# Order of TensorE's work in the first two experts of a mixture-of-experts step

**Trace summary.** How to read it: one execution, slowest core, us unless ns; L and a number is a source line. 1 busy time by engine, 2 the same in 40 slices (tenths; PEclk the granted TensorE clock), 3 DMA queues, 4 the chain that set the end, 5 groups by cost and what they waited for, 6 DMA issues and landing times.

```text
span 1183.1 us, 14703 instructions
## 1 busy us (share of the span) xinstructions
PE 1141.3 (96%) x5743; PEld 548.6 (46%) x5743; DVE 404.0 (34%) x707; ACT 305.9 (26%) x499; POOL 39.7 (3%) x96
## 2 busy tenths in 40 slices
PE   7999999999999999999999999999989999999896
PEld 5889799883333333333333333333333333333232
DVE  5455684633231313232333222222222231313135
ACT  6762543442111111112111111111111111111124
POOL 2004300000000000000000000000000000000000
PEclk9999999999999999999999999999999999999998
DMA  9940545778999999999999999999999999999994
GB/s 358 339 202 1 233 156 201 289 293 366 410 427 429 428 429 429 427 430 427 428 430 428 427 431 428 427 430 427 428 430 426 429 429 428 428 428 428 428 426 191
DMA packets 35794, 444.53 MB, mean 376 GB/s; under 512 B 4180, under 2 KB 4756, under 8 KB 8112
## 3 DMA queue, kind: packets, MB, share of 16 engines
q1 hardware_dynamic: 28432, 352.60, 71.4%
q10 hardware_dynamic: 6192, 88.10, 17.6%
q0 software_dynamic: 1136, 3.36, 0.7%
HBM read 440.31 MB, written 3.73 MB: 375 GB/s over the span
## 4 chain that ended last, share of the span: by engine, by line
PE 88%; DMA 8%; ACT 1%; DVE 1%; another core or an unknown queue 1%; SPq 0%; issue 0%; DVEq 0%; ACTq 0%
PE ps L479 34%; PE ps L493 17%; PE ps L338 15%; DMA regionA<-in_w_up 7%; PE ps L448 6%; PE ps L486 2%; PE ps L500 2%; PE ps L501 2%; PE ps L462 2%; PE ps L471 1%; ACT roundedA L329 1%; PE ps L1956 1%; PE ps L1968 1%; PE ps L1762 1%; PE ps L468 1%
## 5 line engine op out<-in xcount | busy, mean ns | idle before, releaser
L479 PE MATMUL ps<-regionA,regionP 128*64 128x512 f32 x1024 | 227.4, 598 | 13.1 <-DMA regionA<-in_w_up 13.0
L479 PE MATMUL ps<-regionB,regionP 128*64 128x512 f32 x1024 | 233.8, 598 | 6.0 <-DMA regionB<-in_w_up 4.8
L493 PE MATMUL ps<-regionD,regionP 128*64 128x512 f32 x992 | 224.8, 595 | 0.0
L860 DVE TENSOR_TENSOR regionP<-ps,regionP 128x512 f32<-128x512 f32 (+1 forms) x33 | 22.3, 676 | 388.2 <-PE ps L462 375.9
L479 PEld LDWEIGHTS ps<-regionA,regionP 128*64 128x64 f32 x1024 | 72.3, 137 | 155.8 <-issue 134.6
L479 PEld LDWEIGHTS ps<-regionB,regionP 128*64 128x64 f32 x1024 | 68.0, 136 | 134.9 <-issue 125.8
L493 PEld LDWEIGHTS ps<-regionD,regionP 128*64 128x64 f32 x992 | 68.5, 137 | 129.1 <-issue 128.6
L854 DVE SCALAR_TENSOR_TENSOR roundedP<-regionP,roundedP 64x512 fp32r<-64x512 f32 x62 | 43.8, 746 | 158.0 <-ACT roundedP L692 158.0
L720 ACT ACTIVATE regionP<-ps 128x512 f32<-128x512 f32 x31 | 18.5, 597 | 291.6 <-PE ps L448 291.6
L897 DVE TENSOR_TENSOR regionP<-ps,regionP 128x1024 f32<-128x1024 f32 (+1 forms) x48 | 58.5, 1220 | 94.0 <-PE ps L501 87.1
L448 PE MATMUL ps<-regionP 128*64 128x512 f32 x372 | 85.2, 592 | 0.0
(11 more groups left out here) (317 smaller groups left out, 1148.6 us busy)
## 6 DMA issues: line engine op xcount, KB each, us to landing
regionB<-in_w_up SPq DMA_DIRECT2D x64, 2048.0 KB, 32.9
regionA<-in_w_up SPq DMA_DIRECT2D x64, 2048.0 KB, 33.5
regionD<-in_w_down ACTq DMA_DIRECT2D x42, 2048.0 KB, 14.3
regionD<-in_w_down SPq DMA_DIRECT2D x20, 2048.0 KB, 21.4
regionD<-in_w_mv SPq DMA_DIRECT2D x4, 1024.0 KB, 20.5
regionD<-in_w_out SPq DMA_DIRECT2D x4, 1024.0 KB, 8.0
regionD<-in_w_mq SPq DMA_DIRECT2D x4, 1024.0 KB, 4.8
regionB<-in_w_mk SPq DMA_DIRECT2D x4, 512.0 KB, 8.2
```

The lines of the kernel that those rows point to most:

```text
L479: ins = pe.matmul(ps[64 * half:64 * half + 64, n_, :], XTe[:, k % 4, k // 4, :], w[:, k, 1024 * half + 512 * n_:1024 * half + 512 * n_ + 512],
L493: ins = pe.matmul(ps[64 * n_:64 * n_ + 64, at_bank, :], rows[:, k, :], w[:, k, 512 * n_:512 * n_ + 512], start=(k == 0), stop=(k == KT - 1))
```

**Timings so far.**

| what | value |
|---|---|
| time, median of 3 (lowest, highest) | 1184.15 us (1184.11, 1184.74) |
| the profiled execution: its own time, its span | 1185.0 us, 1183.1 us |
| mean granted TensorE clock, share of full | 0.994 |
| PE (TensorE matmul) busy | 1141.3 us, 96% |
| DVE (VectorE), ACT (ScalarE) busy | 404.0 us (34%), 305.9 us (26%) |
| moved by DMA | 444.53 MB, mean 376 GB/s |
| L479, up product from A / from B, busy | 227.4 / 233.8 us |
| L479, idle before, from A / from B | 13.1 us / 6.0 us, mostly for `in_w_up` by DMA |
| quarter load of A / of B, issue to landing, median | 33.5 us / 32.9 us |

**Computes.**

```python
logits = t @ w_router + b_router
top_v, top_i = lax.top_k(logits, TOP_K)          # 4 of 32
gates = softmax(top_v)
for each expert and its block of tokens xb:      # xb = t[tk]
    uu  = xb @ w_up[eid] + b_up[eid]             # 1024 -> 2048
    glu = minimum(uu[:, :1024], 7.0)
    lin = clip(uu[:, 1024:], -7.0, 7.0)
    act = glu * sigmoid(1.702 * glu) * (lin + 1.0)
    yb  = act @ w_down[eid] + b_down[eid]        # 1024 -> 1024
    out[tk] += yb * wt
```

**Change tried.** Expert 0's third quarter now runs ahead of expert 1's gather. Its fourth quarter is split in its two channels, 6 and 7, with the turn of expert 1's gathered rows between them. `gates_turn` and the first pair's `slots_turn` run right behind channel 7, ahead of expert 1's first quarter, where before they ran behind that quarter and expert 0's `turn`. The first pair's slots are turned in PSUM bank 6 instead of 7, and ScalarE reads them there.

```diff
--- before.py
+++ after.py
@@ -549,22 +549,24 @@
                 up(0, 0, 0, 0)
                 pe.wait_ge(S("tokens_in"), 1)
                 up(0, 0, 0, 1)
+                up(0, 0, 0, 2)
                 pe.wait_ge(S("slots"), 1)
                 pe.wait_ge(S("moe_zero"), 4)
                 gather(pe, 7, 1).then_inc(S("gathered"), 1)
-                up(0, 0, 0, 2)
+                pe.wait_ge(S("upA_in3"), 16)
+                up_product(pe, upA, 6, 1)
                 pe.wait_ge(S("gather_read"), 2)
                 gather_turn(pe, 7).then_inc(S("gather_turned"), 1)
-                up(0, 0, 0, 3)
+                up_product(pe, upA, 7, 1).then_inc(S("up_done"), 1)
+                gates_turn()
+                pe.wait_ge(S("Gm"), 3)
+                slots_turn(pe, 6, 0, 2).then_inc(S("slots_turned"), 1)
 
             def expert_1():
                 pe.wait_ge(S("tokens_in"), 2)
                 pe.wait_ge(S("up_read"), 1)
                 up(1, 1, 0, 0)
                 turn(0)
-                gates_turn()
-                pe.wait_ge(S("Gm"), 3)
-                slots_turn(pe, 7, 0, 2).then_inc(S("slots_turned"), 1)
                 for c_ in range(1, 4):
                     up(1, 1, 0, c_)
                     if c_ == 1:
@@ -670,15 +672,15 @@
                             combine(pe, i, 4 - 2 * i).then_inc(S("combine"), 1)
 
         def moe_act(act):
-            def slots_read(pair, upper, last=False):
+            def slots_read(pair, upper, last=False, at_bank=7):
 
                 for half in range(2):
                     col = NT + (upper if half else 0)
-                    act.activation(gate_col[64 * half:64 * half + 64, :], ps[64 * half:64 * half + 64, 7, col:col + 1],
+                    act.activation(gate_col[64 * half:64 * half + 64, :], ps[64 * half:64 * half + 64, at_bank, col:col + 1],
                                    ACT.Copy).then_inc(S("gate_col"), 1)
                 if last:
-                    act.activation(gate_low, ps[64:128, 7, NT + 1:NT + 2], ACT.Copy).then_inc(S("gate_low"), 1)
-                act.activation(GT[:, :], ps[:, 7, 0:NT], ACT.Copy).then_inc(S("slots_read"), 1)
+                    act.activation(gate_low, ps[64:128, at_bank, NT + 1:NT + 2], ACT.Copy).then_inc(S("gate_low"), 1)
+                act.activation(GT[:, :], ps[:, at_bank, 0:NT], ACT.Copy).then_inc(S("slots_read"), 1)
                 act.wait_ge(S("gate_col"), pair * 2 + 2)
 
             def rows_read(n, h, copied):
@@ -708,7 +710,7 @@
                     act.wait_ge(S("slots_turned"), pair + 1)
                     if not second:
                         act.wait_ge(S("combine"), pair * 3 + 3)
-                    slots_read(pair, 1, last)
+                    slots_read(pair, 1, last, 6 if second else 7)
                 if first:
                     act.wait_ge(S("bdown_in"), 48)
                     act.activation(bias_stack[0:64], Y[0:64, :], ACT.Copy).then_inc(S("bias_high"), 1)
```

**Estimate beforehand.** The prediction took TensorE's row at the joint of experts 0 and 1, then the weight stream, to bound the kernel. D's first reload 1.1 us earlier gave 1184.15 - 1.1 = 1183.1 us, range 1181.7 to 1184.8 us.

**Effect.** About level: a run takes 0.12% more time than it did.

The changed kernel took 1186.24 us in the median of 20 runs (1183.43 to 1187.86), the kernel before 1184.14 us (1182.94 to 1185.38, 20 runs). The ratio is 1.0012 with an interval of 1.0006 to 1.0017: slower by a little, inside the 0.2% band of no change, but clear of noise. The traced execution took 1183.43 us (span 1181.6 us), the lowest of the 20, while that of the kernel before took 1185.0 us, 0.9 us over its median. The two traces therefore show what the change does to the order of the work, but not the loss: between them the changed kernel is the faster one.

A forecast was written before the change was run, and what follows sets the result against it.

The forecast's parts named there:

- TensorE's idle 1.23 us ahead of expert 1: Joint of experts 0 and 1: the 1.9 us of turning gates and slots covers it; first quarter some 0.7 us later.
- All that follows its turn comes 1.1 to 1.2 us earlier: TensorE's work after the turn in expert 1 comes 1.1 to 1.2 us earlier; D's first reload is issued 1.1 us ahead.
- The earlier load fills the dip at 279 us: Weight stream at 279 to 282 us (344 GB/s): A's third load, one gather (2.77 us) earlier, should recover 0.6 us.
- Both bounds: TensorE at the joint and the later weight stream: both give about the same gain, 1.1 us off 1184.15 us.
- The way to a slower kernel: Expert 1's first quarter, 0.7 us later, reloads B late into a dry queue; the dip stays to the end: 1184.9 us.

**Why the prediction was wrong.**

**The main cause.** The loss comes from the early reload of A's third quarter in a kernel in which TensorE meets a new wait for VectorE. With the changed order of TensorE kept and only that one reload held back by 2.6 us, to where it was issued before, the kernel took 1184.33 us instead of 1186.24 us (1185.28 us in a second set); held back by about 5 us it took 1183.57 us, 1.8 us under the changed kernel in the mean (1.3 to 2.3). The kernel before took 1184.14 us. The new wait without the early reload cost nothing (1184.28 us with only the turns of gates and slots moved). The early reload without the new wait gave 1184.83 us with expert 0's quarters alone reordered, 0.7 us over before in the mean (0.1 to 1.3), and holding the reload there took off 0.4 us (-0.3 to 1.1), which does not decide. With the new wait removed from the changed kernel, the early reload cost nothing either (1183.58 us). Most of the loss needs both.

**TensorE's idle 1.23 us ahead of expert 1 would be covered.** Right. The turns of gates and slots now stand there, and expert 1's first quarter starts 0.6 us later, counted from expert 0's start; 0.7 us was forecast.

**"All that follows its turn comes 1.1 to 1.2 us earlier", and with it the issue of D's first reload, 1.1 us.** This is the step that failed, and it was the only term of the sum (1184.15 - 1.1 us). The second quarter of expert 1 did start 1.2 us earlier (288.14 for 289.50 us, from an expert 0 that started 0.2 us earlier). But the bias product behind it needs the low part of the gates from VectorE, and VectorE computes it behind expert 0's clamped product and the next slots. That chain begins with expert 0's turned rows, which come 0.6 us later, not earlier. TensorE waited 1.49 us for it, and the first reload of D went out 0.4 us later than before instead of 1.1 us earlier. The prediction followed one engine's queue and did not follow the semaphore that the next product waits for. With the bias term computed ahead of the clamped product the wait was gone, D's reload went out 1.17 us earlier than before, and the kernel took 1183.58 us, 1.7 us under the changed kernel in the mean (0.9 to 2.4) and inside the range that was forecast.

**The earlier load fills the dip at 279 us, worth 0.6 us.** This failed too. The load was issued 2.6 us earlier and the dip was filled (410 for 344 GB/s), but that gained nothing, and in the changed kernel it cost time. The loads behind it still wait for TensorE's releases, so the idle time came back at 297 to 312 us, where the rate fell to 393, 388, 393, 412 and 289 GB/s (421, 404, 415, 429 and 322 before).

**Both bounds follow TensorE's release of D, so 1.1 us earlier there is 1.1 us at the end.** Not borne out as a rule. With only the turns of gates and slots moved, D's reload went out 0.4 us later and the time did not change (1184.28 us). With the bias term ahead as well it went out 1.17 us earlier than before and the time was 0.2 us under before in the mean (0.8 under to 0.3 over), less than the 1.2 us of the rule.

**The way to a slower kernel.** The prediction named the reload of B by expert 1's first quarter, issued late into a queue that the early third load had drained, with 1184.9 us. It was near the mark: that quarter itself still landed without idle time, but ahead of B's second to fourth quarters the idle time rose from 0.41 to 0.76 us, and ahead of D's first half from 0.99 to 1.43 us. The measured median lies 1.3 us over the 1184.9 us.

**What stays open.** Why idle time of the loads late in expert 1 (ahead of B's second to fourth quarters and D's first half) goes with the time, and idle time ahead of A's third quarter does not. Over nine kernels the mean time follows the late idle time with a correlation of 0.83: from 0.14 us idle and 1183.76 us with the third reload held about 5 us, over 1.20 us and 1183.85 us in the changed kernel with the bias term ahead, to 2.0 to 2.2 us and 1185.56 us in the changed kernel. That was seen afterwards, in one or two traces of each kernel. The landing records show that each load is whole only when the last of sixteen parts has landed, 2.3 to 3.4 us after the first near the end of the kernel before and the changed one. With the reload held about 5 us, fifteen of the sixteen landings moved back by 2.0 us and the last by 1.2 us, so that first and last lay 0.44 us apart where they had been 1.26 us apart; near the end it was 2.0 us, against 2.3 us in the changed kernel. Its 11 runs lay within 1.2 us of each other, where the 20 of the changed kernel spread over 4.4 us. A common pause that brings the parts back in step, against small pauses that let them drift, would fit. But both traced executions of the changed kernel were the lowest of their sets, so no trace shows the late last part that this would need. The mechanism is argued, not shown; that the issue time of this one load moves the kernel by 1.8 us is measured.

**What to carry to other kernels.**

When work is moved on one engine, follow the semaphores that the work behind it waits for: a turn that moved 0.6 us later held a VectorE chain whose end is waited for five microseconds on. When a saturated load stream sets the end, an earlier single load need not gain anything if the next ones still wait for their releases; here it only moved the idle time, to where it cost more. Differences of a tenth of a per cent need many runs, and one trace need not be of a usual run.

**What the runs showed of the hardware.**

The sixteen parts of a load drift apart, from 0.6 us in the first reload of A to 3.4 us in the last in the kernel before, and keep their distance in a full stream: for the last four quarters of A in the kernel before, last less first was 3.3 to 3.4 us each time.

The granted clock of TensorE fell to half of 2.4 GHz, to 1.2 GHz, for 3.4 us late in the kernel, without a change in the code. The kernel before in stretches of 2 us; behind the busy times of PE, PEld, DVE, ACT and POOL stand the granted clock as a share of 2.4 GHz, the DMA share and GB/s:

```profile
888.00:890.00 2.00, 1.76 (x8) 0.70 (x10) 0.00 (x0) 0.00 (x0) 0.00 (x0) 0.84 0.96 410
890.00:892.00 2.00, 2.00 (x6) 0.50 (x6) 0.00 (x0) 0.00 (x0) 0.00 (x0) 0.50 1.00 426
892.00:894.00 2.00, 2.00 (x10) 0.67 (x8) 0.00 (x0) 0.00 (x0) 0.00 (x0) 0.81 1.04 442
```

TensorE had been idle for 2.23 us just before, waiting for a quarter of A, and the 16 matmuls behind that took 5.35 us instead of 3.65 us. In the changed kernel the same happened behind waits of 3.54 and 3.46 us, at 802.37 and 888.03 us, but not behind one of 3.52 us at 743.62 us. The stream ran on at 419 to 439 GB/s behind that point, and TensorE waited for loads again later (1.25 us at 1117.39 us in the kernel before), so nothing shows that these 1.7 us reached the end.
